# Short convolution of the A branch: two channel tiles at a time on four 64x64 tiles of the array, u in four rotating buffers

### What does this kernel compute?

```python
def causal_depthwise_conv(u, hist, w):
    width = w.shape[0]
    seq = u.shape[1]
    full = jnp.concatenate([hist.astype(u.dtype), u], axis=1)
    out = full[:, 0:seq] * w[0]
    for k in range(1, width):
        out = out + full[:, k:k + seq] * w[k]
    return out, full[:, seq:]

# mixer_block: xn (8, 2048, 1024), branches A (short conv), B (state space), C (memory attention)
    sc_b, sc_c, sc_x, z, xbc, dt_raw, q, gates = jnp.split(xn @ w_in, splits, axis=-1)
    conv_u, sc_new = causal_depthwise_conv(sc_c * sc_x, sc_hist, sc_conv_w)     # width 3, 1024 channels
    y_a = (sc_b * conv_u) @ w_sc_out
    ...
    merged = g_a * y_a + g_b * y_b + g_c * y_c
    return merged @ w_merge_o, (sc_new, ssm_conv_new, ssm_new)
```

### What does the change do?

Step A3 of an even channel tile now computes two channel tiles c and c+1, and A3 of an odd tile issues nothing on TensorE. For each of three taps four 64x64 matmuls are issued, one for each half of the input rows (r) and each of the two tiles (h); the result for r goes to bank r, with tile c+h in its rows 64h and up. The channels of B's projection and the rows of w_sc_out are reordered on the host to that order. u rotates through the four buffers of the B branch's convolution input (xb) in place of two of them. The A3 pair stands behind A1 of the next even tile. The sample path gets four copies that bring its convolution into the same order.

```diff
-        if c:
-            o.append((("A3", c - 1), 24))
+        if c % 2 == 0 and c:
+            o[1:1] = [(("A3", c - 2), 30), (("A3", c - 1), 0)]
         return o
...
-    main.append((("A3", 7), 24))
+    main += [(("A3", 6), 30), (("A3", 7), 0)]
...
-    dgA = sb("dgA", [128, 8, 3, 128], BF16)
+    dgA = sb("dgA", [128, 8, 3, 64], BF16)
...
             elif kind == "A3":
                 _, t, c = step
+                if c % 2:
+                    continue
                 n = t * 8 + c
-                bank = take(RS, step, (S("g2"), n + 1))
-                pe.wait_ge(S("u"), n + 1)
+                banks = [take(RS, ("A3", t, c + r), (S("g2"), n + r + 1)) for r in range(2)]
+                pe.wait_ge(S("u"), n + 2)
                 for k in range(3):
-                    ins = pe.eng.matmul(bank[:, :], dgA[:, c, k, :], ub[n % 2][:, k:k + T], start=k == 0, stop=k == 2)
-                ins.then_inc(S("a3_mm"), 1)
+                    for r in range(2):
+                        rows = slice(64 * r, 64 * r + 64)
+                        for h in range(2):
+                            ins = pe.eng.matmul(banks[r][64 * h:64 * h + 64, :], dgA[rows, c + h, k, :], xb[(n + h) % 4][rows, k:k + T],
+                                                start=k == 0, stop=k == 2)
+                        if k == 2:
+                            ins.then_inc(S("a3_mm"), 1)
...
                 if t == 0 and 8 <= c < 16:
-                    diag(dgA[:, c - 8], scw[:, c - 8, :], 3)
+                    diag(dgA[:, c - 8], scw[:, c - 8, :], 3, id64[:])
...
-                u = ub[n % 2]
+                u = xb[n % 4]
                 dve.wait_ge(S("cv_mm"), (t + 1) * 24)
                 dve.wait_ge(S("hst"), (t + 1) * 24)
-                dve.wait_ge(S("a3_mm"), n - 1)
+                dve.wait_ge(S("a3_mm"), n // 2 * 2 - 2)
                 dve.wait_ge(S("u"), n - 7)
...
-                milestone(tt(vTs[:], acc, aA[:, :, 2, :], ALU.mult))
+                for r in range(2):
+                    for h in range(2):
+                        ins = dve.eng.tensor_copy(tmp[64 * h:64 * h + 64, r::2, :], acc[64 * r:64 * r + 64, h::2, :])
+                chain(ins)
+                milestone(tt(vTs[:], tmp, aA[:, :, 2, :], ALU.mult))
...
+            if key[0] == "A" and c0 < C_SCC:
+                blk = pair_blocks(f(inp[nm][0])[:, C_SCB:C_SCB + D], 1)[:, c0 - C_SCB:c0 - C_SCB + ncols]
+            if nm == "w_sc_out":
+                blk = pair_blocks(f(inp[nm][0]), 0)[:, c0:c0 + ncols]
```

### What did one profiled run look like?

One profiled execution on the slowest core, in us unless ns is written; L12 is line 12 of the kernel. 1 busy time (PEld: TensorE's weight loads), 2 busy tenths in 40 slices (PEclk: granted clock), 3 DMA queues, 4 the chain that ended last, 5 costly groups with the idle time before them and its releaser, 6 DMA issues.

```text
span 2001.8 us, 37874 instructions; the slowest of 8 cores (1961.4 to 2001.8 us)
## 1 busy us (share of the span) xinstructions
PE 1837.9 (92%) x12642; PEld 917.6 (46%) x12642; DVE 977.6 (49%) x2205; ACT 901.5 (45%) x2050; POOL 428.8 (21%) x570
## 2 busy tenths in 40 slices
PE   4989989868889999988999999988999999999998
PEld 2544544333344554434444454434444445554553
DVE  4446786122125687523425488723434468743212
ACT  4446664022326666413517576512435667631211
POOL 0013432000000344202320144302321053310000
PEclk9899999989999999999999999999999999999999
DMA  9697779999997987988985555587985433365653
GB/s 214 118 178 153 138 143 167 196 191 182 184 210 185 228 201 168 215 219 191 263 233 181 147 152 143 148 206 194 240 234 183 159 101 110 106 170 138 159 121 101
DMA packets 63180, 349.03 MB, mean 174 GB/s; under 512 B 7136, under 2 KB 8800, under 8 KB 36864
## 3 DMA queue, kind: packets, MB, share of 16 engines
q0 software_dynamic: 27968, 161.30, 45.4%
q1 hardware_dynamic: 35024, 185.31, 26.9%
HBM read 405.21 MB, written 69.56 MB: 237 GB/s over the span
## 4 chain that ended last, share of the span: by engine, by line
PE 70%; DMA 15%; DVE 5%; issue 5%; ACT 4%; DVEq 0%; POOL 0%; ACTq 0%; SPq 0%; POOLq 0%
PE ps L761 35%; DMA WR<-wpk 9%; PE ps L1066 6%; PE ps L998 5%; PE ps L860 4%; PE ps L1015 3%; DMA wsc<-WR 3%; DMA WR<-wsc 2%; PE ps L840 2%; PE ps L766 2%; PE ps L885 1%; PE ps L887 1%; PE ps L1027 1%; PE ps L938 1%; PE ps L852 1%
## 5 line engine op out<-in xcount | busy, mean ns | idle before, releaser
L761 PE MATMUL ps<-G,WR 128*128 128x512 bf16 (+1 forms) x4160 | 936.2, 375 | 60.8 <-DMA WR<-wpk 49.5
L761 PEld LDWEIGHTS ps<-G,WR 128*128 128x128 bf16 x4160 | 394.9, 99 | 495.4 <-issue 116.5
L1974 POOL DMA_DIRECT2D WR<-wpk x115 | 63.5, 553 | 884.3 <-PE ps L766 253.5
L1559 DVE SCALAR_TENSOR_TENSOR sA<-sA,ps 128x512 f32<-128x512 f32 x96 | 65.9, 686 | 242.7 <-PE ps L1015 151.3
L1553 DVE TENSOR_TENSOR HB<-sA,ps 128x512 bf16<-128x512 f32 x88 | 60.3, 687 | 238.0 <-PE ps L761 168.8
L1351 ACT ACTIVATE Ltt<-ps,nbi 128x128 bf16<-128x128 f32 x512 | 146.5, 375 | 53.3 <-PE ps L887 52.7
L1066 PE MATMUL ps<-WR,HB 128*128 128x512 bf16 x704 | 157.4, 384 | 6.6 <-DMA WR<-wpk 6.6
L1460 ACT ACTIVATE sA<-ps 128x512 f32<-128x512 f32 x88 | 52.3, 597 | 174.6 <-PE ps L761 174.5
L998 PE MATMUL ps<-G,WR 128*128 128x512 bf16 x512 | 120.9, 379 | 5.1 <-DVE G L1797 4.6
L860 PE MATMUL ps<-WR,G 128*128 128x512 bf16 x512 | 120.3, 383 | 5.3 <-DVE HB L1559 3.2
L1015 PE MATMUL ps<-YN,WR 128*128 128x512 bf16 x512 | 117.9, 384 | 0.0
(11 more groups left out here) (264 smaller groups left out, 2729.8 us busy)
## 6 DMA issues: line engine op xcount, KB each, us to landing
WR<-wpk POOLq DMA_DIRECT2D x73, 1024.0 KB, 11.7
WR<-wsc SPq DMA_DIRECT2D x71, 1024.0 KB, 6.3
wsc<-WR SPq DMA_DIRECT2D x27, 1024.0 KB, 11.5
WR<-wpk POOLq DMA_DIRECT2D x32, 768.0 KB, 10.1
WR<-wsc SPq DMA_DIRECT2D x32, 768.0 KB, 4.8
G<-st_ssmT POOLq DMA_DIRECT2D x12, 1024.0 KB, 13.0
sssmT<-G POOLq DMA_DIRECT2D x12, 1024.0 KB, 9.0
wsc<-WR SPq DMA_DIRECT2D x12, 768.0 KB, 8.1
```

The costliest lines, as they stand in the source:

```text
L761: ins = pe.eng.matmul(bank[:, t0:t0 + cn], w3[:, k, c0:c0 + 128], G1[:, k, t0:t0 + cn], start=k == 0, stop=k == 7)
L1559: return dve.eng.scalar_tensor_tensor(out=out, in0=in0, scalar=scalar, in1=in1, op0=op0, op1=op1)
L1974: eng.dma_start(out=WR[i % NSLOT][:, 0:n], in_=src).then_inc(loaded(i)[0], 16)
```

### How long did it take before?

| | before |
|---|---|
| median of 3 runs | 1990.2 us (1989.88 to 1994.54) |
| profiled execution's own time | 2003.37 us |
| its span on the slowest core | 2001.8 us (all cores 1961.4 to 2001.8) |
| granted TensorE clock, mean of each core | 0.977 to 0.985 |
| PE busy | 1837.9 us, 92%, 12642 matmuls |
| DVE, ACT, POOL busy | 49%, 45%, 21% |
| chain that ended last, by engine | PE 70%, DMA 15%, DVE 5%, issue 5%, ACT 4% |

### What happened to the run time?

Change in run time: +0.79%.

The changed kernel takes 2008.6 us (median of 6 runs, 2004.56 to 2010.09) against 1992.1 us for the kernel before: a ratio of 1.0079 with a 95% interval of 1.0064 to 1.0095, slower by 16.6 us. The profiled execution took 2010.09 us, with a span of 2008.5 us on its slowest core, and its granted TensorE clock was 0.975 to 0.983 on the eight cores. The profiled execution of the kernel before was a long one (2003.37 us), so the two differ by 6.7 us only; stretches, and not whole spans, are compared between them.

What follows compares the result with a forecast made beforehand. TensorE was taken to set the pace in the scan mixed with the A branch. Of 8.8 us saved there (0.55 us a pair), 5.5 us were to reach the end, giving 1984.5 us, likely between 1976 and 1993.

Steps and rivals of the forecast that it cites:

- The saving on TensorE: Convolution in the scan mixed with the A branch: a pair of channel tiles saves 0.55 us, 8.8 us in all.
- What reaches the end: Of 8.8 us saved, 0.4 us kept in the first token tile, 1.3, 1.7 and 2.1 in the others, together 5.5.
- The strongest way to the other side: TensorE stalls for u behind a VectorE backlog, about 1.3 us at each of 12 pairs, 15.6 us, giving 1997 us.
- The first token tile: Weight stream ends last soon after the A branch, a 14.60 us wait, so only 0.4 us of the saving is kept.

### Why was the prediction wrong?

The prediction said that TensorE sets the pace in the scan stretch, that a pair of channel tiles on four 64x64 tiles saves it 0.55 us (8.8 us in sixteen pairs), that 5.5 us of this reach the end, and that the time would be 1984.5 us with a range of 1976 to 1993 (1990.2 less 5.5 is 1984.7). It came out at 2008.6 us against 1992.1, a ratio of 1.0079 (1.0064 to 1.0095).

**The saving on TensorE** was nearly right. A pair takes 0.42 us less, not 0.55: the trace shows 0.78 us from its start to the next group's, and about 0.1 us for entering the 64x64 tiles, which the estimate had left out. The Trainium skill's page "TensorEngine Tiling (Array Packing)", section "Key Properties", says that changing the tiling mode drains TensorE; the trace agrees, at about 0.1 us on the way in. Sixteen pairs at this rate save about 6.7 us of TensorE time.

**What reaches the end** is the step that failed. The prediction counted 5.5 of the 8.8 us as time won, because the convolution's matmuls lie on the chain with few and short waits, and put nothing into its sum for the new place of the steps, which it took for a shift of a few microseconds either way. TensorE does fill the stretch before: in the third token tile it is busy for 97% of it (189.22 of 194.60 us), with 5.3 us of waits for other engines. But VectorE is busy for 71% (138.35 us) and ScalarE for 61% (119.13 us), all take their steps in the order of one list, and TensorE waits for what they make, so a new order makes new waits. The change moved the convolution of odd channel tiles from behind the third projection (A4) of the next tile to ahead of its second (A2), and that of even tiles one projection later; the last pair of each token tile stayed at its place.

With this order, its pairs and its four buffers of u, but three full 128x128 matmuls a channel tile, the kernel is slower than before by a ratio of 1.0057 (1.0034 to 1.0080), about 11 of the 16.6 us lost. So the main cause is the convolution's new place in the list, which every engine follows; it is not the 64x64 tiles. A new place alone is enough: in the kernel before, one channel tile at a time, with full matmuls and two buffers, the step of every tile but the last moved from behind the third projection to ahead of the second costs a ratio of 1.0061 (1.0030 to 1.0092), about 12 us (6 to 18). That run moves more steps than the change did, so it shows that a place can cost this much, and not which of the change's moves did.

**Where the time went** is seen in the scan stretches: their medians over the eight cores sum to 814.3 us against 799.5, 14.8 us more, close to the loss, though the part of the first tile need not reach the end. It does not sit in one wait. On the slowest core TensorE's waits that the profile names grow from 5.3 to 8.6 us in the third tile and from 4.3 to 9.3 in the fourth, for products of VectorE and ScalarE of different kinds; at 0.42 us a pair the tiles save 1.7 us in each.

A wait costs more than its length. Behind the longest one in the fourth tile, 2.14 us for a product of VectorE, the granted clock falls to its lower level, 1.2 GHz, for 3.4 us on five of the eight cores: their stretch takes 199.4 to 199.6 us, against 197.7 us on the three cores where the clock stays full and 194.4 to 194.6 us before. Over all four stretches the clock is at the lower level for 8.5 us a core before and 19.6 us in the changed kernel (means of eight cores, one execution each). At half the rate the 11.1 us more are worth about 5.5 us, an estimate. With full matmuls in the new order it is 8.5 us, as before, and the kernel loses all the same.

VectorE's own time also grew: with the same 280 instructions it is busy 144.43 us in the third tile, against 138.35. The profile shows how. These are a small operation of the softmax on VectorE, and GpSimd beside it with the issue of a DMA and a run of three instructions, after:

```profile
1152.04 0.77 POOL L1993 DMA_DIRECT2D X<-cache_v  x1
1152.15 3.77 DVE L1563 TENSOR_SCALAR smx<-smx 128x2 f32<-128x2 f32 x1
...
1152.83 1.06 POOL L2020 TENSOR_TENSOR xddt<-HB,dsd 128x512 bf16<-128x512 bf16 x1
...
1153.84 1.05 POOL L2030 TENSOR_TENSOR Sf<-Sf,eac 128x512 f32<-128x512 f32 x1
...
1154.84 1.04 POOL L2049 TENSOR_TENSOR sB<-HB,cons 128x512 f32<-128x512 bf16 x1
...
1156.01 0.47 ACT L1423 ACTIVATE sCt<-ps,smx 128x256 bf16<-128x256 f32 x1 [1.16 <-DVE smx L1563]
```

and the same operation before, when GpSimd was idle and its run started 1.97 us later:

```profile
1151.12 0.17 DVE L1556 TENSOR_SCALAR smx<-smx 128x2 f32<-128x2 f32 x1
...
1153.09 1.05 POOL L2009 TENSOR_TENSOR xddt<-HB,dsd 128x512 bf16<-128x512 bf16 x1
...
1153.97 2.73 DVE L1553 TENSOR_TENSOR yb<-yb,sB 128x512 f32<-128x512 f32 x1 [0.17 <-DVE yb L1553]
...
1154.10 1.05 POOL L2019 TENSOR_TENSOR Sf<-Sf,eac 128x512 f32<-128x512 f32 x1
...
1155.10 1.04 POOL L2038 TENSOR_TENSOR sB<-HB,cons 128x512 f32<-128x512 bf16 x1
```

An operation on two columns takes 0.17 us in one order and 3.77 us in the other, where it starts while GpSimd issues the DMA and ends when GpSimd's three instructions end, and everything behind it in VectorE's queue waits with it. Before, another operation was caught, which started during the first of the three (2.73 us). The Trainium skill's page "SBUF — State Buffer", section "SBUF: two separate sides", says that VectorE and GpSimd share one pair of ports under an exclusive lock, and that the lock is held for a whole instruction; the trace agrees that one waits for the other, at 3.77 us against 0.17, but here the wait lasted until the third instruction had ended. Which operations are caught depends on the order, so a step moved by one place can lengthen steps that it has nothing to do with.

That these collisions make the loss is not shown, and three runs speak against it. With the kernel before and its convolution put down for fewer columns in the list, VectorE is busy for 145.98 us in the third tile, more than in the changed kernel, and the time is that of before (a ratio of 0.9997, 0.9976 to 1.0018). With the pair on 64x64 tiles one place later, behind the second projection, it is busy for 137.70 us, less than before, and the time is longer (1.0063, 1.0037 to 1.0088). With the single step between the second and third projections the stretches grow by 7.7 us in sum, while VectorE's busy time in the third tile is 139.29 us, only 0.9 us more. (Each figure is of its kernel's slowest core.)

**The strongest way to the other side** was that TensorE would stall for u, the convolution's input that VectorE makes, by 1.3 us at each of twelve pairs, 1997 us in all. The direction was right and the mechanism was not: TensorE's idle time just ahead of the pairs is 5.0 us in sum on the slowest core, 1.5 us of it in one wait for VectorE and 3.5 us in six pieces for which no engine is named, against the 15.6 us forecast. Its 1.3 us need about 1.8 us for the making of u (3.46 + 1.3 - 2.94), for which it had no row; VectorE's three operations of it take 0.17, 0.16 and 0.68 us in the trace before.

**What stays open.** The rest of the loss, between the 12 us of the place alone and the 16.6 us of the whole change, is within the intervals of these comparisons. One piece of it is shown in the trace: in the last token tile the scan's steps stood between VectorE's two products of a pair, and the first output projection waited 2.14 us; with the two steps adjacent that stretch fell from 199.4 to 195.4 us, but the other tiles' did not, and the time stayed at 1.0059 (1.0036 to 1.0081). At a later place, between the second projection (A2) and the third (A4), the single step costs a ratio of 1.0049 (1.0012 to 1.0085), the pair on 64x64 tiles 1.0063 (1.0037 to 1.0088) and the pair with full matmuls 1.0036 (0.9992 to 1.0080). The four buffers of u were not timed by themselves. Four 64x64 tiles at the old place, behind A4, were not timed either, so whether their 6.7 us could be won there is not known.

The clock is a lead that no run isolates. In the scan stretches the three kernels with 64x64 tiles have 19.6, 16.2 and 15.8 us at the lower level, and the same orders with full matmuls 8.5, 14.9 and 11.9 us (means of eight cores, one execution each), so the tiles may cost something this way. Time and stretches also part where the clock differs: with the pair behind A2 the stretches are 5.9 us longer than before and the time is about 12 us longer by its ratio, at a mean granted clock of 0.980 against 0.982; with fewer columns put down they are 4.2 us longer and the time is not, at 0.983 against 0.982.

**The first token tile** was rightly judged as far as the traces tell: what happens to its scan stretch is swallowed by the waits for weights behind it. On the slowest core that stretch ends 6.6 us later than before (359.4 against 352.8 us), and the second tile's begins 0.6 us later (651.5 against 650.9). On the three other cores of its die it ends 0.6 to 4.3 us later, and the second tile's begins at most 0.2 us later; on the other die the two executions differ too much there to tell.

### What carries over to other kernels?

In a stretch where several engines are each busy 60% to 97% of the time and follow one list of steps, time saved on the busiest engine is not time won, and the place of a step in the list is a change of its own: time it alone before the arithmetic that it came with. A wait of TensorE is to be priced with the lower clock that may follow it: here 2.14 us of waiting were followed by 3.4 us at 1.2 GHz, which made the stretch 1.9 us longer on five of eight cores. When a change both shortens an operation and moves it, compare the length of the stretch core by core first; in the last two token tiles it repeats within about 3 us on all eight cores, and mostly within 0.2 among those whose clock stayed full, while whole runs scatter by more. It shows where time was lost, but not always what the whole kernel loses, so both are needed. Look also for short operations of VectorE that take microseconds beside a run of GpSimd.

### What did the runs show of the hardware that was not expected?

A copy of two columns on VectorE took 0.16 us at its median and 2.67 us at its longest, which started during the first of three GpSimd instructions in a row and ended with the last:

```profile
L1759 DVE COPY xb<-histA x16: 156/164/2674, 209.0 to 1684.2; 128x2 bf16<-128x2 bf16 x16
```

The longest such copy before took 1.01 us:

```profile
L1752 DVE COPY ub<-histA x32: 154/163/1006, 207.7 to 1705.0; 128x2 bf16<-128x2 bf16 x32
```

One entry of the list for each channel tile, moved by one or two projections with no instruction changed, cost 0.5% to 0.6% of the whole time.
